# Moving two tiles of the last sums of a mixture of experts from VectorE into TensorE's PSUM banks

### Which function is being tuned?

```python
    y = jnp.zeros((B * S, Dm), jnp.float32)
    for e in range(N_EXPERTS):
        a = jax.nn.silu(x @ w_g[e]) * (x @ w_u[e])
        y = y + gate[:, e:e + 1] * (a @ w_d[e]).astype(jnp.float32)
    ...
    xp = xp + hier_moe(...)      # and the same for xs
y_prompt = rmsnorm(xp, g_final)
y_sample = rmsnorm(xs, g_final)
```

### Which lines change?

TensorE adds the residual of tile 0 and of tile 2 in the banks of the last rows, by matmuls with the identity, and the two gated gathered rows of tile 2 by matmuls with a diagonal matrix of its gates (`sample_gate`, made early by VectorE). Square and final product read the banks of tiles 0 and 2 directly. Tile 1 stays as it was; its banks and those of tile 2 are exchanged. The last expert's up product and all behind it now stand in the branches of the test on the count of rows, which TensorE reads before it and no longer behind it.

```diff
-        last_sums = [[pS[0][:, 0:512], pS[0][:, 512:1024]], [pTr[0][:, :], pTr[1][:, :]],
-                     [pA[0][0:NS_TOK, :], pA[1][0:NS_TOK, :]]]
+        last_sums = [[pS[0][:, 0:512], pS[0][:, 512:1024]], [pA[0][:, :], pA[1][:, :]],
+                     [pTr[0][0:NS_TOK, :], pTr[1][0:NS_TOK, :]]]
+        final_rows = [pS[0][:, :], xres[:, 1, :], pTr_both[0:NS_TOK, :]]
+        sample_gate = [pT[0:NS_TOK, k * NS_TOK:(k + 1) * NS_TOK] for k in range(2)]
...
-                act.wait_ge(xfin_ready, t + 1)
-                act.activation(oall[0:rows, t, :], xres[0:rows, t, :], ACT.Square, accum_out=ss[0:rows, cs]).then_inc(sq_done, 1)
+                act.wait_ge(xfin_ready[t], 1)
+                act.activation(oall[0:rows, t, :], final_rows[t], ACT.Square, accum_out=ss[0:rows, cs]).then_inc(sq_done, 1)
...
+            def add_rows(t, opens):
+
+                for half in range(2):
+                    for ps in [slice(0, 64), slice(64, 128)][0:ROWS[t] // 64]:
+                        mm(last_sums[t][half][ps, :], ident[ps, ps], xres[ps, t, half * 512:(half + 1) * 512], start=opens, stop=False)
+
+            def add_gated_sample(k):
+
+                pe.wait_ge(yg_in[2][k], 16)
+                for half in range(2):
+                    last = mm(last_sums[2][half], sample_gate[k], ygat[0:NS_TOK, 2, k, half * 512:(half + 1) * 512], start=False, stop=k == 1)
+                return last
+
+            def last_expert_alone():
+
+                base, x = NE - SLOTS_W, SLOTS_W - 1
+                pe.wait_ge(sample_gate_ready, 1)
+                add_rows(2, True)
+                product(base, x, 1)
+                last_rows(0, 0, True, False)
+                turn_act(NE - 1, 1)
+                last_rows(0, 1, True, False)
+                down(base, x)
+                last_rows(0, 2, False, False)
+                pe.wait_ge(summed, 2)
+                add_rows(0, False)
+                last_rows(1, 0, False, True).then_inc(xfin_ready[0], 1)
+                last_rows(1, 2, False, False).then_inc(sample_added, 1)
+                last_rows(1, 1, False, True).then_inc(last_added, 1)
+                pe.wait_ge(sample_added, 1)
+                add_gated_sample(0)
+                add_gated_sample(1).then_inc(xfin_ready[2], 1)
...
                 if first:
                     base = NE - SLOTS_W
-                    for x in range(SLOTS_W):
+                    for x in range(SLOTS_W - 1):
                         expert(base, x, rows=x < SLOTS_W - 2)
-                    last_rows(0, 0)
-                    turn_act(NE - 1, 1)
-                    last_rows(0, 1)
-                    down(base, SLOTS_W - 1)
-                    last_rows(0, 2)
-                    for t in range(TILES):
-                        last_rows(1, t)
+                    product(base, SLOTS_W - 1, 0)
+                    turn_act(NE - 2, 0)
+                    down(base, SLOTS_W - 2)
                     return
...
             most = pe.value_load(cnti[0:1, 0:1], min_val=0, max_val=NTOK)
             with pe.If(most > SLOTS):
+                last_expert_of_round()
                 pe.wait_ge(x_added, TILES)
...
+            with pe.Else():
+                last_expert_alone()
...
                 sum_both(0)
                 sum_both(1)
-                add_last(0, xfin_ready)
-                sum_both(2)
-                add_last(1, xfin_ready)
-                add_last(2, xfin_ready)
+                dve.wait_ge(summed, 4)
+                add_last(1, 1, xfin_ready[1])
```

More of the change, by code:

```diff
@@ L280, in build @@
         pA = [ctx.enter_context(nc.psum_tensor(f"pA{b}", [P, 512], F32)) for b in range(2)]
-        pTr = [ctx.enter_context(nc.psum_tensor(f"pTr{b}", [P, 512], F32)) for b in range(2)]
+        pTr_both = ctx.enter_context(nc.psum_tensor("pTr", [P, 1024], F32))
+        pTr = [pTr_both[:, b * 512:(b + 1) * 512] for b in range(2)]
         pS = [ctx.enter_context(nc.psum_tensor(f"pS{b}", [P, 1024], F32)) for b in range(2)]
-        last_sums = [[pS[0][:, 0:512], pS[0][:, 512:1024]], [pTr[0][:, :], pTr[1][:, :]],
-                     [pA[0][0:NS_TOK, :], pA[1][0:NS_TOK, :]]]
+        last_sums = [[pS[0][:, 0:512], pS[0][:, 512:1024]], [pA[0][:, :], pA[1][:, :]],
+                     [pTr[0][0:NS_TOK, :], pTr[1][0:NS_TOK, :]]]
+        final_rows = [pS[0][:, :], xres[:, 1, :], pTr_both[0:NS_TOK, :]]
+        sample_gate = [pT[0:NS_TOK, k * NS_TOK:(k + 1) * NS_TOK] for k in range(2)]
         prompt_s = [pS[1][:, 0:512], pS[1][:, 512:1024]]
@@ L403, in build @@
         summed = sem("summed")
-        xfin_ready = sem("xfin_ready")
+        xfin_ready = [sem(f"xfin_ready{t}") for t in range(TILES)]
+        sample_gate_ready = sem("sample_gate_ready")
+        sample_added = sem("sample_added")
         root_done = sem("root_done")
@@ L1606, in turn_last, with last_rows @@
                 last.then_inc(last_turned, 1)
-            def last_rows(e, t):
+            def last_rows(e, t, opens, closes):
                 pe.wait_ge(y_copied, NE - 1 + e)
@@ L1612, in last_rows, with last_expert_of_round @@
                     last = mm(last_sums[t][half], to_last[half * SLOTS:(half + 1) * SLOTS, e, OFF[t]:OFF[t] + ROWS[t]],
-                              ysb[half * SLOTS:(half + 1) * SLOTS, e, :], start=e == 0, stop=e == 1)
-                if e:
-                    last.then_inc(last_added, 1)
+                              ysb[half * SLOTS:(half + 1) * SLOTS, e, :], start=opens, stop=closes)
+                return last
[7 more added lines that the diff above has]
+                    last = mm(last_sums[2][half], sample_gate[k], ygat[0:NS_TOK, 2, k, half * 512:(half + 1) * 512], start=False, stop=k == 1)
+                return last
+            def last_expert_alone():
[16 more added lines that the diff above has]
+                add_gated_sample(1).then_inc(xfin_ready[2], 1)
+            def last_expert_of_round():
+                base, x = NE - SLOTS_W, SLOTS_W - 1
+                product(base, x, 1)
+                turn_act(NE - 1, 1)
+                down(base, x)
+                for t in range(TILES):
+                    last_rows(0, t, True, False)
+                    last_rows(1, t, False, True).then_inc(last_added, 1)
             def experts(r):
@@ L2071, in last_kept @@
                 nv.tensor_copy(to_last, pS[1][:, :].rearrange("p (e t) -> p e t", e=2)[:, :, 0:NTOK]).then_inc(to_last_ready, 1)
+                for k in range(2):
+                    ins = nv.tensor_scalar(sample_gate[k], ident[0:NS_TOK, 0:NS_TOK], gate[0:NS_TOK, k, 2:3], None, ALU.mult)
+                ins.then_inc(sample_gate_ready, 1)
             def expert(n, b, first=False, first_turned=False, rows=True):
@@ L2111, in experts, with add_last @@
                     turned(n + NE - 1, 1)
-            def add_last(t, done):
+            def add_last(t, added, done):
                 rows = ROWS[t]
[L2116 to L2119, removed]
+                dve.wait_ge(last_added, added)
                 for half in range(2):
@@ L2123, in add_last, with sum_tile @@
                 ins.then_inc(done, 1)
-            def sum_tile(t, k, done):
+            def sum_tile(t, k, done, dst=None):
                 rows = ROWS[t]
@@ L2129, in sum_tile @@
                 dve.wait_ge(yg_in[t][k], 16)
-                nv.scalar_tensor_tensor(x, ygat[0:rows, t, k, :], gate[0:rows, k, t:t + 1], x, ALU.mult, ALU.add).then_inc(done, 1)
+                nv.scalar_tensor_tensor(x if dst is None else dst, ygat[0:rows, t, k, :], gate[0:rows, k, t:t + 1], x, ALU.mult, ALU.add).then_inc(done, 1)
             def final(t):
@@ L2137, in final @@
                 dve.wait_ge(rstd_done, n + 1)
-                nv.scalar_tensor_tensor(oall[0:rows, t, :], xres[0:rows, t, :], rstd[0:rows, 2 * n:2 * n + 1], gfin[0:rows, :], ALU.mult, ALU.mult).then_inc(yout_ready, 1)
+                nv.scalar_tensor_tensor(oall[0:rows, t, :], final_rows[t], rstd[0:rows, 2 * n:2 * n + 1], gfin[0:rows, :], ALU.mult, ALU.mult).then_inc(yout_ready, 1)
             experts(0)
@@ L2147, in _ @@
                 for t in range(TILES):
-                    add_last(t, x_added)
+                    add_last(t, t + 1, x_added)
                 dve.wait_ge(idx_in, 32)
@@ L2159, in _ @@
                     dve.wait_ge(summed, t + 1)
-                    sum_tile(t, 1, xfin_ready)
+                    sum_tile(t, 1, xfin_ready[t], final_rows[t])
             with dve.Else():
@@ L2169, in sum_both @@
                     sum_tile(t, 1, summed)
-                    dve.wait_ge(summed, 2 * t + 2)
                 sum_both(0)
                 sum_both(1)
-                add_last(0, xfin_ready)
-                sum_both(2)
-                add_last(1, xfin_ready)
-                add_last(2, xfin_ready)
+                dve.wait_ge(summed, 4)
+                add_last(1, 1, xfin_ready[1])
             for t in range(TILES):
```

### What does the profiler show before the change?

The page is one execution under the profiler, slowest core; times in us unless marked ns, Lnnn a source line. Parts: engine busy times, 40 slices in busy tenths (PEclk is TensorE's granted clock), DMA queues, the critical chain, the costliest instruction groups (busy, mean ns, idle before and its releaser), DMA issues.

```text
span 843.2 us, 12487 instructions
## 1 busy us (share of the span) xinstructions
PE 747.0 (89%) x5132; PEld 453.3 (54%) x5132; DVE 198.2 (24%) x513; ACT 121.7 (14%) x283; POOL 105.7 (13%) x195
## 2 busy tenths in 40 slices
PE   5999999999999999999999988878878888888983
PEld 3677665555854665655555545444545545445441
DVE  2002344236432063621111101101101101111117
ACT  3111221114212144010000000000000000000002
POOL 2110000100011001021211211111211112111020
PEclk9999999999999999899999999999999999999997
DMA  9964982250067424599999999999999999999993
GB/s 267 371 248 150 353 271 91 73 206 1 1 230 308 153 104 174 217 403 381 402 422 402 416 411 417 406 399 405 418 411 424 421 418 421 416 425 422 427 395 96
DMA packets 58591, 260.85 MB, mean 309 GB/s; under 512 B 13417, under 2 KB 29825, under 8 KB 45840
## 3 DMA queue, kind: packets, MB, share of 16 engines
q1 hardware_dynamic: 49904, 244.54, 74.0%
q0 software_dynamic: 7456, 15.60, 5.2%
q10 hardware_dynamic: 1184, 0.04, 0.1%
HBM read 248.24 MB, written 24.44 MB: 323 GB/s over the span
## 4 chain that ended last, share of the span: by engine, by line
PE 59%; DMA 34%; DVE 5%; issue 1%; ACT 0%; SPq 0%; POOL 0%; POOLq 0%; DVEq 0%
DMA ring<-in_w_exp_gate 22%; PE pA L1556 12%; PE pA L1107 12%; PE pA L1113 7%; PE pS L1583 7%; DMA ring<-in_w_exp_up 5%; DMA ahead<-in_w_exp_gate 4%; PE pA L1130 3%; PE pS L1570 2%; DMA ring<-y_d,slot 2%; DMA ring<-in_w_in 1%; PE pS L1196 1%; PE pA L1140 1%; PE pS L1175 1%; PE pA L1431 1%
## 5 line engine op out<-in xcount | busy, mean ns | idle before, releaser
L1556 PE MATMUL pA<-ring,zone 128*64 128x256 f32 x1536 | 179.1, 387 | 32.0 <-DMA ring<-in_w_exp_up 19.8
L1556 PEld LDWEIGHTS pA<-ring,zone 128*64 128x64 f32 x1536 | 114.7, 139 | 97.0 <-DMA ring<-in_w_exp_up 33.9
L1583 PE MATMUL pS<-ring,zone 128*64 128x512 f32 x384 | 89.4, 608 | 15.0 <-DVE zone L2042 13.5
L1107 PE MATMUL pA<-hT,ring 128*128 128x320 f32 x320 | 88.1, 434 | 1.6 <-DVE hT L1693 1.2
L2031 DVE TENSOR_TENSOR zone<-zone,pA 128x256 f32<-128x256 f32 x32 | 13.5, 421 | 277.8 <-ACT zone L1019 277.8
L1107 PEld LDWEIGHTS pA<-hT,ring 128*128 128x128 f32 x320 | 60.0, 190 | 26.0 <-DVE hT L1693 1.4
L1556 PE MATMUL pA<-ahead,zone 128*64 128x256 f32 x512 | 58.6, 381 | 11.0 <-DMA ahead<-in_w_exp_up 7.0
L1026 ACT ACTIVATE zone<-pS 128x512 f32<-128x512 f32 x32 | 19.1, 597 | 314.2 <-PE pS L1583 314.2
L1583 PEld LDWEIGHTS pS<-ring,zone 128*64 128x64 f32 x384 | 26.6, 138 | 60.0 <-issue 44.8
L1556 PEld LDWEIGHTS pA<-ahead,zone 128*64 128x64 f32 x512 | 37.8, 137 | 32.0 <-DMA ahead<-in_w_exp_up 11.4
L745 POOL COPY idx_cur<-srow 64x1 uint32 (+1 forms) x30 | 5.5, 182 | 307.8 <-PE pTr L1541 289.2
(11 more groups left out here) (306 smaller groups left out, 717.2 us busy)
## 6 DMA issues: line engine op xcount, KB each, us to landing
ring<-in_w_exp_gate SPq DMA_DIRECT2D x24, 2048.0 KB, 36.6
ring<-in_w_exp_up SPq DMA_DIRECT2D x24, 2048.0 KB, 36.4
ring<-in_w_exp_down SPq DMA_DIRECT2D x24, 2048.0 KB, 36.3
ahead<-in_w_exp_gate SPq DMA_DIRECT2D x8, 2048.0 KB, 33.8
ahead<-in_w_exp_up SPq DMA_DIRECT2D x8, 2048.0 KB, 37.6
ahead<-in_w_exp_down SPq DMA_DIRECT2D x8, 2048.0 KB, 36.8
ring<-in_w_in SPq DMA_DIRECT2D x6, 2048.0 KB, 14.1
y_d<-zeros SPq DMA_DIRECT2D x1, 8192.0 KB, 43.1
```

The source lines that it names most:

```text
L1107: last = mm(bank[:, 0:n], w[:, c, m * P:(m + 1) * P], xT[:, c, 0:n], start=c == 0, stop=c == C - 1)
L1556: last = mm(pA[b][half * SLOTS:(half + 1) * SLOTS, x * HF:(x + 1) * HF], xeT[:, b, c, :], w[:, c, half * HF:(half + 1) * HF], start=c == 0 ...
L1583: last = mm(pS[b][half * SLOTS:(half + 1) * SLOTS, 0:512], aT[:, b, f, :], w[:, f, half * 512:(half + 1) * 512], start=f == 0, stop=f == F ...
```

### How fast was the old version?

| what | before |
|---|---|
| time, median of 3 runs | 844.14 us (844.02 to 846.36) |
| the profiled execution: own time, span | 845.24 us, 843.2 us |
| PE busy | 747.0 us (89%) |
| DVE busy | 198.2 us (24%) |
| ACT busy | 121.7 us (14%) |
| chain that ended last, by engine | PE 59%, DMA 34%, DVE 5% |

### Faster or slower?

Change in run time: +0.74%.

The changed kernel takes 851.48 us, the median of 4 runs (851.33 to 852.97), beside 844.62 us of the kernel before (4 runs). The ratio is 1.0074, with a 95% interval of 1.0056 to 1.0092: slower by some 6 us by the ratio (the medians lie 6.9 us apart).

The account below looks back on a forecast made before the run. Expert-weight arrival was taken to bound the kernel up to the last expert, then VectorE the end; 1.7 us gained against 1.6 us of delay (1.2 + 1.7 - 1.25) summed to about zero: 844.1 us, between 842.4 and 848.2.

Parts of the forecast that it names:

- the moved sums free it: End of kernel: with 5.1 us of adds moved from VectorE to TensorE, VectorE's last scaling ends 1.7 us earlier.
- Tile 2's residual ahead of the product: TensorE, before the last up product: two matmuls in the same row half, estimated at 1.7 us.
- the 1.25 us that TensorE waited there anyhow: TensorE's waiting ahead of the last up product, subtracted from the added delay there: 1.25 us.
- The branch: TensorE, ahead of the last up product: branch over the long code of the other rounds, allowed 1.2 us.
- its other side: Branch idles TensorE for 2 us or more, residual and product run at lowered clock: 848 us; chance of slower 0.24.
- the 4 us given: Residual and last up product at a mean granted clock of 0.68 would add about 4 us.
- a sum that still holds the branch at 1.2 us: Delay ahead of the last up product: 1.2 branch plus 1.7 residual less 1.25 waiting, 1.6 us, against 1.7 gained.
- the upper bound of 848.2 us: Whole kernel time: upper end of the predicted range, 842.4 to 848.2 us.

### Why was the prediction wrong?

The prediction said no change, 844.1 us; the kernel took 851.48 us and became some 6 us slower. The main cause is TensorE's taken jump over the long code of the other rounds. The change put the last up product and all behind it into the branches of the test on the count of rows, so that this jump now lies ahead of the product. It keeps TensorE idle for 3.56 us, and behind the idle time the granted clock is at half for part of the work. With the same test and the same work, but the taken arm placed first, so that the jump comes only behind the last expert, the stretch from the last gate product to VectorE's last scaling took 32.83 us in place of 39.79. (Before the change it took 33.74.)

The 6.96 us between the first two are accounted for line by line:

| part of the stretch | taken arm first | changed kernel | difference |
|---|---|---|---|
| idle before tile 2's residual | 0 | 3.56 | 3.56 |
| tile 2's residual, start to start of the up product | 1.85 | 3.55 | 1.70 |
| last up product, start to start of the next matmuls | 3.61 | 5.24 | 1.63 |
| rest, to VectorE's last scaling | 18.48 | 18.48 | 0 |

The rows add up to 6.89 us; the 0.07 us left are mostly the overlap of the down product's end with the residual. So about half of the price is the stall and half the lower clock behind it.

Point by point:

- VectorE set the end before, and the moved sums free it: right. Behind the up product, from its next matmuls to VectorE's last scaling, the stretch fell from 838.57 - 818.65 = 19.92 to 18.48 us, a gain of 1.44 us where 1.7 were predicted.
- Tile 2's residual ahead of the product was priced at 1.7 us, and measured 1.85 us at full clock. Less the 1.25 us that TensorE waited there anyhow, it takes about 0.6 us of that gain back. Without the far jump ahead of the last product the change is thus worth 0.9 us of the stretch: 32.83 us in three kernels that moved the jump behind the last expert or shortened it, against 33.74 us. That is one profiled execution of each, and the 33.74 us hang on the landing of the gathered rows (the chain that ended last there runs through it until 828.04 us). The whole times do not confirm the gain: ratio 0.9985 (0.9971 to 1.0000) with the last expert outside the test, 1.0007 (0.9992 to 1.0021) with the taken arm first.
- The branch was priced at 1.2 us, from the 0.69 us that ScalarE loses at its own test, with something added for the longer code. This is the step that failed: the jump left 3.56 us of idle time. The 0.69 us were no measure of it: ScalarE's record of its test is 0.05 us long in the trace before, while TensorE's jump stood in the same trace, at its old place behind the last expert, where nothing waits for it, with 3.53 us. At the new place it took 6.17 us, 2.66 of them under the down product. By an estimate from these two rows, a jump of 3.53 us would have left a gap of about 0.9 us there, near the 1.2 allowed. So what broke the sum is that the jump took longer at its new place.
- With the stall mis-sized, the granted clock was wrong too. The prediction let residual and product run at full speed and named the lower clock only as its other side, at 848 us. That chain came about as described there, idle time and then the lower clock, which alone cost 1.70 + 1.63 = 3.3 us, near the 4 us given. But those 848 us add the clock to a sum that still holds the branch at 1.2 us; with 3.56 us for it the same sum gives about 850.5 us. So the 848 us, and the upper bound of 848.2 us, were too low.

In the prediction's own terms the measured 6.05 us are 3.56 for the jump, 1.85 for the residual, less 1.25 of waiting, 3.33 for the clock, and less 1.44 of gain.

The test alone, put into the kernel before with no sum moved, gives the counterproof: gap 3.35 us, up product 5.36 us, stretch 2.53 us longer, ratio 1.0036 (1.0017 to 1.0055). There TensorE is 3.78 us late behind the up product, but only 2.53 us of it reach the end, which hangs on VectorE; the changed kernel, whose end hangs on TensorE, feels all of it.

What the engine does in the jump is inferred from the DMA queues. This is the line of the instruction queue in the changed kernel's gap, from 815.7 to 819.3 us (queue, kind: packets, MB, share of 16 engines):

```profile
q8 instruction: 1, 0.02, 1.9%
```

The traces have seven taken jumps of this kind (the share is that of the 16 DMA engines while the record lasts):

| kernel | matmuls jumped over | record of the test, us | DMA share | packet starts, us into the record |
|---|---|---|---|---|
| changed kernel | some 950 | 6.17 | 0.99 | 3.7 |
| before, test put ahead, no sum moved | some 950 | 6.00 | 0.99 | 3.5 |
| changed, arm cut to 500 | some 500 | 5.97 | 0.97 | 3.5 |
| before | some 900 | 3.53 | 0.06 | 1.0 |
| changed, last expert outside the test | some 900 | 3.93 | 0.05 | 1.6 |
| changed, taken arm first (jump at the end) | some 950 | 3.63 | 0.02 | 1.0 |
| changed, arm cut to 60 | some 60 | 1.56 | 1.00 | none in it |

In the first three rows the jump lies ahead of the last up product, in the next three behind the last expert. In each of these six far jumps one packet of 0.02 MB in the instruction queue falls into the record, and the record ends 1.40 to 1.45 us after the packet. That speaks for a fetch of the code on the far side, which comes later where expert weights and gathered rows fill the queues. The places of the jumps differ as well, so it is not shown that the DMA load alone makes the difference of some 2.5 us.

The Trainium skill, "Runtime: NRT & Kernel Launch", section "Instruction fetch mechanics", says: "A taken branch whose target isn't in the current 2-page window forces a DMA fetch of the target page before execution can continue". The traces agree in kind: a packet and a record of 3.5 to 6.2 us with far jumps, and neither a packet nor a gap with the near one.

### What carries over to other kernels?

Put the arm that is taken in practice first, so that the engine falls into it, and keep far jumps off the path that sets the end: here a far jump ahead of the last product turned a gain of 0.9 us of the stretch into a loss of 6 us. Before a branch is moved, read its record at its old place (3.53 us here), and ask what it will meet at the new one, where the DMA queues were full and it took 6.17 us. Price a stall of TensorE together with what follows it, since part of the matmuls behind the idle time ran at half the clock and nearly doubled the bill. When the time of a change is a few us and the executions scatter by as much, measure the stretch that it touches from one event to another: three kernels agreed on 32.83 us there, while their times lay between 843.88 and 847.22 us in the same executions.

### What did the runs show of the hardware that had not been expected?

- A taken jump of TensorE over some 500 or 950 matmuls of code took 5.97 to 6.17 us with the DMA engines busy and left the matmuls idle for 3.31 to 3.56 us; over some 900 or 950 it took 3.53 to 3.93 us with the DMA engines nearly idle. A jump over some 60 took 1.56 us and left no gap, and falling into an arm took 0.07 us.
- ScalarE's record of the test on the same count was 0.05 us long and TensorE's 3.53 us, in the same trace before.
- After these gaps the residual's four matmul records took 2.73 or 3.62 us in place of 1.93, and the up product 5.31 to 6.20 us in place of 3.67; in the changed kernel the granted clock was 0.51 and then 0.68.
- The records of the full clock begin at 12.02 to 19.70 us of an execution, and the last gate product, 800 us behind, started up to 3.3 us later where they began late.
- Two fp32 matmuls that use the same half of the rows ran one behind the other (1.93 us for tile 2's residual), against 1.08 us for a pair in the two halves, so that two matmuls moved to TensorE can cost nearly double those that it already had.
